# RWKV heads: products with one stationary block joined over two moving blocks of one buffer

### What is the reference?

```python
def _rwkv7_step(state, inp):
    r_t, w_t, k_t, v_t, a_t, b_t = inp
    sa = jnp.einsum('bhvk,bhk->bhv', state, a_t)
    state = (state * w_t[:, :, None, :] + sa[..., None] * b_t[:, :, None, :]
             + v_t[..., None] * k_t[:, :, None, :])
    return state, jnp.einsum('bhvk,bhk->bhv', state, r_t)

def _rwkv7_time_mix(...):
    ...
    xs = (seq_first(rh), seq_first(heads(decay)), seq_first(kh), seq_first(vh),
          seq_first(-kk), seq_first(kk * ah))
    state0 = jnp.zeros((b, RWKV_HEADS, HEAD_DIM, HEAD_DIM), f32)
    _, ys = lax.scan(_rwkv7_step, state0, xs)
    ...
    return (y * g) @ w_o, v_first
```

### Which lines change?

The weight ring and the work area become slices of one buffer, so that one access pattern can name a block of either one and a second block at any distance from it. Where one stationary block was multiplied with two moving blocks of 64 columns by two matmuls, one matmul now has both as a moving operand of 2 x 64 columns: `Yi` with `MV` and `s_` (the `UG` banks), and the second half of `UG` with `NM` and `a_` (the new `HW` banks, which hold what was `HT` and the first half of `WZ`). The second half of `WZ` gets banks of its own (`Z`), filled after `HW`. Evictions and waits follow the new names.

```diff
--- before.py
+++ after.py
@@ -216,7 +216,10 @@
 
 
         SLOT, SLOTS, MORE = 2048, 8, 9
-        ring_w = sb_both("ring_w", SLOTS * SLOT)
+        WORK = 26496
+        arena = sb_both("arena", SLOTS * SLOT + WORK)
+        ring_w, work = arena[:, 0:SLOTS * SLOT], arena[:, SLOTS * SLOT:]
+        rounded_at["ring_w"], rounded_at["work"] = rounded_at["arena"], rounded_at["arena"] + 4 * SLOTS * SLOT
         arrived = [sem(f"arrived_{i}") for i in range(SLOTS + MORE)]
         units = []
         unit_at = {}
@@ -285,7 +288,7 @@
                         r = (full[ring], k + 1)
                     sp.wait_ge(*r)
                 if name.startswith("w_ro."):
-                    await_moved(sp, "HT1.0.1")
+                    await_moved(sp, "Z1.0.1")
                     step = ("0.0", "0.4", "1.0", "1.4").index(name[5:])
                     if step:
                         peek(sp, f"dY{step - 1}.1.1")
@@ -365,9 +368,7 @@
         stat = sb("stat", [P, 256])
         cossin = sb("cossin", [P, T, 2, 64])
         post = sb("post", [P, T], I32)
-        WORK = 26496
         EXTRA = 12288
-        work = sb_both("work", WORK)
 
         def C(name):
             a, b = CONST[name]
@@ -2221,6 +2222,15 @@
         HT = RB[:, 6144:7168].rearrange("p (q n) -> p q n", q=8)
         SS = RB[:, 7168:8192].rearrange("p (b q n) -> p b q n", b=2, q=8)
         WZ = view(20480, 2, 8, P)
+        in_ring = lambda at: at
+        in_work = lambda at: SLOTS * SLOT + at
+        MV_AT = (in_ring(2048), in_work(2048))
+        NM_AT = (in_ring(4096), in_work(4096))
+
+        def two_blocks(w, first, second):
+
+            one = arena[w, first:first + HD]
+            return bass.AP(tensor=one.tensor, offset=one.offset, ap=[one.ap[0], [second - first, 2], [1, HD]])
         HALVES = (slice(0, CH), slice(CH, P))
         LEVELS = 5
         NP_ = RH // 2
@@ -2463,9 +2473,8 @@
                     for i in range(4):
                         h = 4 * g + i
                         for w in HALVES:
-                            nc.tensor.matmul(ps[w, i * P:i * P + HD], Yi[t][w, h], MV[t][w, h], start=True, stop=True)
-                        for w in HALVES:
-                            mm = nc.tensor.matmul(ps[w, i * P + HD:(i + 1) * P], Yi[t][w, h], tok(s_, w, h),
+                            mm = nc.tensor.matmul(ps[w, i * P:(i + 1) * P].rearrange("p (b n) -> p b n", b=2), Yi[t][w, h],
+                                                  two_blocks(w, MV_AT[t] + h * HD, in_work(16384 + t * D + h * HD)),
                                                   start=True, stop=True)
                     mm.then_inc(full["A"], 1)
             for half in range(2):
@@ -2479,38 +2488,36 @@
                     for w in HALVES:
                         mm = nc.tensor.matmul(ps[w, o], NM[t][w, h, 3 * CH:], tok(v_, w, h), start=False, stop=True)
                 mm.then_inc(full["A"], 1)
-                pair = [fill(pe, "D", f"WZ{c}.{t}.{half}") for c in range(2)]
+                pair = [fill(pe, "D", f"HW{c}.{t}.{half}") for c in range(2)]
                 for q in range(4):
                     for c, w in enumerate(HALVES):
                         for par, p in enumerate(HALVES):
                             h = 8 * half + 2 * q + par
-                            nc.tensor.matmul(pair[c][p, q * P:q * P + HD], UG[w, h, HD:], tok(a_, w, h), start=True, stop=True)
+                            mm = nc.tensor.matmul(pair[c][p, q * P:(q + 1) * P].rearrange("p (b n) -> p b n", b=2),
+                                                  UG[w, h, HD:],
+                                                  two_blocks(w, NM_AT[t] + h * 256 + CH, in_work(14336 + t * D + h * HD)),
+                                                  start=True, stop=True)
+                            if q == 3 and par:
+                                mm.then_inc(full["D"], 1)
+                pair = [fill(pe, "D", f"Z{c}.{t}.{half}") for c in range(2)]
+                for q in range(4):
                     for c, w in enumerate(HALVES):
                         for par, p in enumerate(HALVES):
                             h = 8 * half + 2 * q + par
-                            nc.tensor.matmul(pair[c][p, q * P + HD:(q + 1) * P], tok(a_, w, h), UG[w, h, 0:HD],
+                            nc.tensor.matmul(pair[c][p, q * HD:(q + 1) * HD], tok(a_, w, h), UG[w, h, 0:HD],
                                              start=True, stop=False)
                     for c, w in enumerate(HALVES):
                         for par, p in enumerate(HALVES):
                             h = 8 * half + 2 * q + par
-                            mm = nc.tensor.matmul(pair[c][p, q * P + HD:(q + 1) * P], tok(k_, w, h), tok(v_, w, h),
+                            mm = nc.tensor.matmul(pair[c][p, q * HD:(q + 1) * HD], tok(k_, w, h), tok(v_, w, h),
                                                   start=False, stop=True)
                             if q == 3 and par:
                                 mm.then_inc(full["D"], 1)
-                pair = [fill(pe, "D", f"HT{c}.{t}.{half}") for c in range(2)]
-                for q in range(4):
-                    for c, w in enumerate(HALVES):
-                        for par, p in enumerate(HALVES):
-                            h = 8 * half + 2 * q + par
-                            mm = nc.tensor.matmul(pair[c][p, q * CH:(q + 1) * CH], UG[w, h, HD:], NM[t][w, h, CH:2 * CH],
-                                                  start=True, stop=True)
-                            if q == 3 and par:
-                                mm.then_inc(full["D"], 1)
 
         def scan_pe(pe, ch):
 
             t, c = ch // 2, ch % 2
-            await_moved(pe, f"HT1.{t}.1")
+            await_moved(pe, f"Z1.{t}.1")
             pe.wait_ge(sem("state"), ch)
             w = HALVES[c]
             pair = [fill(pe, "D", f"yS.{ch}.{par}") for par in range(2)]
@@ -2817,18 +2824,17 @@
             V = nc.vector
             for half in range(2):
                 q4 = slice(4 * half, 4 * half + 4)
+                for c, w in enumerate(HALVES):
+                    ps = take(dve, "D", f"HW{c}.{t}.{half}")
+                    v = ps[:, :].rearrange("p (q n) -> p q n", q=4)
+                    V.tensor_tensor(HT[:, q4, w], v[:, :, 0:HD], AR[t][:, q4, 1, w], ALU.add)
+                    V.tensor_tensor(WZ[:, c, q4, 0:HD], v[:, :, HD:], bc(C("eye2"), 4, 1), ALU.add).then_inc(moved["D"], 1)
                 for c in range(2):
-                    ps = take(dve, "D", f"WZ{c}.{t}.{half}")
-                    v = ps[:, :].rearrange("p (q n) -> p q n", q=4)
-                    V.tensor_tensor(WZ[:, c, q4, 0:HD], v[:, :, 0:HD], bc(C("eye2"), 4, 1), ALU.add)
-                    V.tensor_copy(WZ[:, c, q4, HD:], v[:, :, HD:]).then_inc(moved["D"], 1)
-                for c, w in enumerate(HALVES):
-                    ps = take(dve, "D", f"HT{c}.{t}.{half}")
-                    V.tensor_tensor(HT[:, q4, w], ps[:, 0:256].rearrange("p (q n) -> p q n", q=4), AR[t][:, q4, 1, w],
-                                    ALU.add).then_inc(moved["D"], 1)
+                    ps = take(dve, "D", f"Z{c}.{t}.{half}")
+                    V.tensor_copy(WZ[:, c, q4, HD:], ps[:, 0:256].rearrange("p (q n) -> p q n", q=4)).then_inc(moved["D"], 1)
 
         def first_state_dve(dve):
-            await_moved(dve, "WZ1.0.1")
+            await_moved(dve, "Z1.0.1")
             dve.wait_ge(sem("fch"), 1)
             nc.vector.tensor_tensor(SS[:, 1], WZ[:, 0, :, HD:], bc(fch[:, 0], HD, 2), ALU.mult).then_inc(sem("state"), 1)
 
@@ -2871,7 +2877,7 @@
 
             L = links["pool"]
             h16 = lambda v: v.rearrange("p (h d) -> p h d", h=RH)
-            await_moved(pool, "WZ1.0.1", "g.1.1")
+            await_moved(pool, "Z1.0.1", "g.1.1")
             for t in range(T):
                 b = gated_bias[t]
                 L(nc.gpsimd.tensor_tensor(h16(b), h16(v_[:, t]), bc(rst[:, 4 + t], HD, 2), ALU.mult))
```

### What does the profiler show before the change?

The page is one execution under the profiler, slowest core; times in us unless marked ns, Lnnn a source line. Parts: engine busy times, 40 slices in busy tenths (PEclk is TensorE's granted clock), DMA queues, the critical chain, the costliest instruction groups (busy, mean ns, idle before and its releaser), DMA issues.

```text
span 1302.0 us, 20925 instructions
## 1 busy us (share of the span) xinstructions
PE 1187.7 (91%) x9023; PEld 859.9 (66%) x9023; DVE 735.8 (57%) x1181; ACT 247.0 (19%) x427; POOL 92.3 (7%) x86
## 2 busy tenths in 40 slices
PE   6999999899876669999999999899999889999997
PEld 5855644556433334996588888667689774788886
DVE  5547421214221112665778777776966657877774
ACT  5412201221000002433100000445222011100000
POOL 2010000010000000120000000000300532000000
PEclk9999999899988889999999999999999999999999
DMA  9653135177999999532855550336100318755500
GB/s 345 209 190 129 65 128 197 63 283 300 421 421 418 421 420 399 195 138 98 289 179 177 193 195 1 97 131 208 41 4 4 100 37 271 231 178 192 194 1 32
DMA packets 106500, 247.27 MB, mean 190 GB/s; under 512 B 7122, under 2 KB 61409, under 8 KB 93987
## 3 DMA queue, kind: packets, MB, share of 16 engines
q1 hardware_dynamic: 106212, 245.71, 51.7%
q0 software_dynamic: 144, 0.15, 0.0%
q10 hardware_dynamic: 46, 0.01, 0.0%
HBM read 244.80 MB, written 1.05 MB: 189 GB/s over the span
## 4 chain that ended last, share of the span: by engine, by line
PE 76%; DVE 10%; DMA 9%; ACT 2%; SPq 2%; issue 1%; POOL 0%; DVEq 0%
PE bank L483 13%; PE bank L482 13%; PE bank L484 13%; PE bank L345 9%; PE bank L331 6%; DMA work<-expert_w_gate 5%; PE bank L2432 4%; PE bank L1350 4%; DMA ring_w<-expert_w_gate 3%; PE bank L1365 2%; SPq L301 1%; DVE ring_w_rounded L2278 1%; PE bank L1401 1%; PE bank L1088 1%; PE bank L1792 1%
## 5 line engine op out<-in xcount | busy, mean ns | idle before, releaser
L482 PE MATMUL bank<-work_rounded,work_rounded 128*128 128x512 f32 (+2 forms) x704 | 276.6, 393 | 9.0 <-DVE work_rounded L1726 5.2
L484 PE MATMUL bank<-work_rounded,work_rounded 128*128 128x512 f32 (+2 forms) x704 | 272.8, 387 | 0.0
L483 PE MATMUL bank<-ring_w_rounded,work_rounded 128*128 128x512 f32 (+2 forms) x576 | 224.2, 389 | 0.0
L482 PEld LDWEIGHTS bank<-work_rounded,work_rounded 128*128 128x128 f32 x704 | 132.4, 188 | 37.3 <-issue 5.7
L484 PEld LDWEIGHTS bank<-work_rounded,work_rounded 128*128 128x128 f32 x704 | 132.1, 188 | 25.3
L483 PEld LDWEIGHTS bank<-ring_w_rounded,work_rounded 128*128 128x128 f32 x576 | 108.3, 188 | 19.9 <-issue 0.2
L345 PE MATMUL bank<-ring_w,work 128*128 128x512 f32 x256 | 112.1, 594 | 3.1 <-ACT work L1151 1.4
L1726 DVE TENSOR_TENSOR ring_w_rounded<-ring_w,work_rounded 128x1024 fp32r<-128x1024 f32 x84 | 102.9, 1225 | 2.9
L1244 ACT ACTIVATE work<-bank 128x256 f32<-128x256 f32 x52 | 20.1, 386 | 420.4 <-PE bank L484 340.3
L345 PEld LDWEIGHTS bank<-ring_w,work 128*128 128x128 f32 x256 | 47.8, 190 | 60.7 <-issue 56.6
L331 PE MATMUL bank<-ring_w,work 128*128 128x512 f32 x192 | 83.5, 593 | 0.9 <-DVE work L455 0.9
(11 more groups left out here) (448 smaller groups left out, 1850.8 us busy)
## 6 DMA issues: line engine op xcount, KB each, us to landing
ring_w<-ffn_w_down SPq DMA_DIRECT2D x22, 1024.0 KB, 5.0
ring_w<-expert_w_gate SPq DMA_DIRECT2D x16, 1024.0 KB, 17.0
ring_w<-expert_w_up SPq DMA_DIRECT2D x16, 1024.0 KB, 21.5
work<-expert_w_down SPq DMA_DIRECT2D x16, 1024.0 KB, 26.5
work<-expert_w_up SPq DMA_DIRECT2D x13, 1024.0 KB, 20.8
ring_w<-expert_w_down SPq DMA_DIRECT2D x12, 1024.0 KB, 25.0
work<-ffn_w_gate SPq DMA_DIRECT2D x12, 1024.0 KB, 5.4
work<-ffn_w_up SPq DMA_DIRECT2D x12, 1024.0 KB, 8.0
```

Source lines behind the costliest of these rows:

```text
L482: nc.tensor.matmul(out, lhsT[0], rhs[0], start=first, stop=False)
L483: nc.tensor.matmul(out, lhsT[0], rhs[1], start=False, stop=False)
L484: return nc.tensor.matmul(out, lhsT[1], rhs[0], start=False, stop=last)
```

### How fast was the old version?

| | us |
|---|---|
| median of 3 runs | 1306.59 |
| lowest, highest | 1297.56, 1308.74 |
| the profiled execution, its own time | 1304.06 |
| its span | 1302.0 |
| TensorE matmul busy in the span | 1187.7 (91%) |
| VectorE busy | 735.8 (57%) |
| ScalarE busy | 247.0 (19%) |
| chain that ended last: share of TensorE | 76% |

### Faster or slower?

New time over old: 0.9924, so faster.

| | before | after |
|---|---|---|
| median, us (8 runs of each) | 1302.39 | 1293.32 |
| lowest, highest, us | 1297.56, 1308.74 | 1291.56, 1295.15 |
| the profiled execution, us | 1304.06 | 1292.58 |
| its span, us | 1302.0 | 1290.8 |

The recorded ratio is 0.9924 (95% interval 0.990 to 0.9948). The medians differ by 9.1 us, by which the kernel became faster.

A forecast was written before the change was run, and what follows sets the result against it. TensorE's passes were taken to end the changed stage last, limited by columns streamed. Joining 0 us, halts 2.5 us and evictions some 0.4 us made about 3 us: 1306.6 - 3 = 1303.6 us, range 1297 to 1309 us.

The forecast's parts named there:

- Joining saves almost nothing of the streams: TensorE passes of the chunk stage: columns streamed through a quadrant limit, not instruction count; joining saves 0 us, within 0.6 us.
- Halts in the middle of runs of products are instructions arriving late, and fewer instructions shorten them: Chunk stage, both tiles: a quarter fewer instructions and longer passes give 2.5 us back of 3.7 us of halts.
- the three halts that were counted: Chunk-stage halts with no releaser named: 1.06 and 1.78 us in the first tile, 0.84 us in the second.
- The evictions at the end of the second tile start earlier: Second tile's end, evictions holding the scan 2.1 us: they start after 64 passes' worth of columns instead of 96, some 0.4 us.
- Everything else stays: Everything behind the changed stage follows on the same engine, with no further term in the sum of about 3 us.
- The way to a slower kernel, halves far apart streaming at half the speed: Joined passes of both tiles double: 5.6 us per tile, 11 us in all, to 1317 us; slower by over 1%: 0.04.

### Why was the prediction wrong?

The prediction was 1303.6 us, 3 us below the 1306.6 us of three runs, with a range down to 1297 us. Measured were 1293.32 us, 9.1 us below the 1302.39 us of the kernel before in eight runs. So of the 10.3 us between prediction and measurement 4.2 us lie in the starting point, as the three runs stood above the eight, and 6.1 us in the sum. The direction was right; the sum lacked its largest term.

**The main cause: two separate gains, and at the same mean granted clock the larger one has nothing to do with the joined products.** (Times at the same clock come from one straight line of span against mean granted clock through 127 executions, read at 0.970.) By making one buffer of the weight ring and the work area, the change put the work area 65536 bytes behind the ring, where it had been 103200. This shortened the passes of all the layers that multiply in three passes, 2000 of them with 512 columns, from about 230 to 227.5 ns; added up pair by pair from the two traces this is 6.5 us. With the kernel after and its work area moved by 32 bytes alone, the passes were back at 230.7 ns and the kernel took 1300.86 us; moved by 256 bytes it took 1292.79 us. That is 8.1 us between the medians, 7.3 us at the same clock, and 5.7 us when each is taken against the runs of the kernel before beside it. The second gain is the joined products: with every one of them split again, and all else as after, the kernel took 1297.56 us, 4.2 us more (3.7 us at the same clock).

What the prediction did count, joins and order without the better place, is the kernel with the work area moved by 32 bytes: 2.6 us below the kernel before beside it, not clear of noise, and 4.4 us at the same clock. The 3 us predicted were of that size.

Point by point:

1. **Joining saves almost nothing of the streams: right.** The prediction counted 0 us within 0.6 us, because single passes of 64 columns already kept each quadrant busy for 58 ns. Joined passes on the diagonal took 54.5 ns in place of 2 x 29 ns, 64 of them per tile, so 0.2 us per tile.
2. **Halts in the middle of runs of products are instructions arriving late, and fewer instructions shorten them: right, the size too small.** Expected were 2.5 us back of the 3.7 us in the three halts that were counted. In the chunk stages all of them sum to 4.6 us before and 0.9 us after. Over all the kernels they came to 3.4 to 4.6 us in the five traces with single products, and to 0.9 to 1.2 us in the three with joined ones. The trace of before also shows what the halts wait for. The instruction queue moves one block of 16,384 bytes every 3.5 to 4.5 us there, and TensorE goes on a similar time behind each:

| block landed, us | halt ended, us | between, us |
|---|---|---|
| 1003.25 | 1004.72 | 1.47 |
| 1007.35 | 1008.79 | 1.44 |
| 1011.33 | 1012.78 | 1.45 |
| 1058.85 | 1060.10 | 1.25 |
| 1062.58 | 1063.95 | 1.37 |

   Neighbouring halts within a tile lie 256 TensorE instructions apart in this trace, those that wait on semaphores counted. A pair of weight load and pass on four quadrants takes 15 ns, so 256 instructions would last 1.9 us (an estimate from that time), and in none of the eight traces do two blocks start less than 3.3 us apart. The joined pass does the columns of two in one pair, and most blocks then arrive in time. The Trainium skill says in "Runtime: NRT & Kernel Launch", section Instruction fetch mechanics, that the instruction memory is refilled in blocks of 16 KiB, 256 instructions, and that the cost of crossing a block is mostly hidden. The trace agrees on the blocks; in this stage the crossing was not hidden, at up to 1.78 us.
3. **The evictions at the end of the second tile start earlier: right.** The expected gain was 0.4 us. From the last pass of the second tile's stage to the first pass of the scan behind it, it took 1.84 us in all four kernels with the old order and 1.31 to 1.47 us in all four with the new one, a gain of 0.4 to 0.5 us. With the new order but no joins the two stages took 28.8 us, with the old order and the same place of the buffers 29.5 us.
4. **Everything else stays: wrong, and this is the step that failed.** The prediction took "one buffer" for a means to write an access pattern and put its effect on all other stages at nothing, without a reason. A buffer that moves moves every operand in it, and here that was worth about 6 us: 6.5 us over the passes, pair by pair. The profile of before offered the number to ask about: 704 + 704 + 768 passes in the largest groups of the three-pass helper, most of them of 512 columns, at some 0.23 us from one to the next about 500 us; 1% of that is 5 us, more than the whole sum that was made.
5. **The way to a slower kernel, halves far apart streaming at half the speed: did not occur.** The halves lie up to 122,880 bytes apart (30,720 elements, first tile's `UG`) and the joined passes took 54.5 ns, less than two single ones.

**What of the place it is.** The pairs of passes that were long are mainly those around a pass whose moving block lies in the ring, when its neighbours stream from the work area. The numbers are from the last layer, at a granted clock of 1.00. From a pass with its moving block in the ring to one with it in the work area took 233.3 ns before and 227.3 ns after; from one in the work area to the next with both in the work area 228.0 and 227.9 ns. The step after that, from the third pass to the first of the next three, has both blocks in the work area: where the second pass had streamed from the ring it took 231.9 ns before and 227.7 after, where from the work area 228.2 and 228.9.

At distances of 65536, 65792 and 103424 bytes, all multiples of 256, the passes were at 227.4 to 227.6 ns and 6.4 to 6.6 us shorter in all; at 103200, 103296 and 65568, none of them multiples of 256 (103296 is one of 128), at 229.9 to 230.7 ns. The first theory, that the work area's own start had to be round, fell: with the start on a multiple of 1024 the kernel took 1302.51 us. One rival stays: no kernel moved the ring, which begins at byte 16512, so a rule on the work area's start alone (128 past a multiple of 256) fits the six places as well as one on the distance. That steps without the ring kept their time speaks for the distance, and a kernel with the ring moved, which was not run, would decide.

In the two gated layers the medians of the steps from ring to work area differ in the same way, 234 against 227 ns, with VectorE idle as well as busy and with the DMA engines idle as well as moving data, so none of these is the cause. Which accesses meet in the memory is not shown.

**What the clock took back.** Without the joins, the better place of the work area alone brought little in the median: 1299.52 us as a neighbour of the ring, 1300.95 us with 224 bytes in front, where 1301.04 us was measured beside them. The mean granted clock was 0.970 and 0.969 in these, against 0.975 in the kernel before beside them. Brought to 0.970, the spans are 1297.3 and 1297.7 us against 1303.8 us. By that reading the whole change was worth 12.0 us at the same clock: about 6.3 us for the place, 3.7 us for the joins (1295.5 to 1291.8 us) and 2 us for the new order (the traces show 0.7 us of this in the stage; the rest is not explained), and some 3 us of it went to more time at the lower of the two clock levels, 1.2 GHz. The two kernels that moved the work area and whose passes stayed long had 0.971, against 0.973 in the kernel before beside them, which is no more than the executions differ by. What brings the lower clock is left open.

### What carries over to other kernels?

Joining two products over one stationary block paid where the supply of instructions limited TensorE (halts with no releaser in the middle of a run, 256 instructions apart), not for the streams. When a change moves a buffer, count it as a change to every engine instruction that reads it, and compare the spacing of passes in stages that the diff does not touch. Here, placing the two buffers that feed neighbouring passes a multiple of 256 bytes per partition apart was worth some 6 to 8 us of 1300.

### What did the runs show of the hardware that was not expected?

- A shift of one buffer by 32 bytes per partition changed 512-column passes from 227.4 to 230.7 ns and the kernel by 6 to 8 us (1300.86 against 1292.79 us, where the shift was 256 bytes).
- In the chunk stages TensorE went on 1.25 to 1.69 us after an instruction block had landed, in all 29 halts of the eight traces (1.25 to 1.47 us in the five of before), and no two blocks started less than 3.3 us apart.
- The mean granted clock of one kernel varied from 0.967 to 0.981 over its executions, and each 0.01 went with 9.1 us; a gain of 6 us in the passes can thus be hidden in the medians of ten runs.
